# A hybrid attention, long-convolution and mixture-of-experts layer: values projected ahead of the keys, key blocks between the first score steps

### What is the reference?

```python
def trunk_layer(x, cond, lp, attend):
    sh1, sc1, gt1, sh2, sc2, gt2 = ada_mod(cond, lp['w_ada'], lp['b_ada'])
    h = rms_norm(x, lp['norm1_g']) * (1.0 + sc1) + sh1
    q, k, v, hy = split_projection(h @ lp['w_in'])
    att = attend(q, k, v)
    hyo = hyena_mixer(hy, lp)
    merged = jnp.concatenate([rms_norm(att, lp['gnorm_att']), rms_norm(hyo, lp['gnorm_hyena'])], axis=-1)
    x = x + gt1 * (merged @ lp['w_out'])
    h2 = rms_norm(x, lp['norm2_g']) * (1.0 + sc2) + sh2
    x = x + gt2 * hier_moe(h2, lp)
    return x, k, v
```

### Which lines change?

The values are projected before the keys. `ada(2, 1)` follows `ada(2, 0)` directly, `ada(2, 2)` follows the second value tile, and `ada(2, 3)` the last one. The key projection is cut into its four blocks: two before the first scores, one in step 0 and one in step 1. The load order, slots and scratch places of the weights follow. The reload of x (on SyncE) and the loads of the gate rows `gt1` (on GpSimd) now wait for the last key block; a root of the Hyena norm is taken before the steps. In `FILL`, five output-product groups move one step earlier or more, and step 14 has none.

```diff
-FILL = {2: [("wh", 0, 0)], 3: [("wh", 1, 0)], 4: [("wh", 2, 0)], 5: [("wh", 3, 0)], 6: [("wh", 0, 1)],
+FILL = {1: [("wh", 0, 0)], 2: [("wh", 1, 0)], 3: [("wh", 2, 0)], 4: [("wh", 3, 0)], 5: [("wh", 4, 0)], 6: [("wh", 0, 1)],
...
-        12: [("wa", 1, 1), ("h2", 0)], 13: [("wh", 3, 1)], 14: [("wh", 4, 0)], 15: [("wa", 2, 0)],
+        12: [("wa", 1, 1), ("h2", 0)], 13: [("wh", 3, 1)], 15: [("wa", 2, 0)],
...
+KEYS_IN = {-1: (0, 1), 0: (2,), 1: (3,)}
+NEW_KEYS_STEP = 1
...
-         (("win", WQ), 1), (("tables",), 3), (("ada", 1, 3), 2), (("win", WK), 2), (("ada", 2, 0), 1), (("win", WV), 1),
-         (("ada", 2, 1), 3), (("ada", 2, 2), 2), (("ada", 2, 3), 3), (("wout", 0), 1), (("wout", 1), 2)]
+         (("win", WQ), 1), (("tables",), 3), (("ada", 1, 3), 2), (("win", WV), 2), (("ada", 2, 0), 1), (("ada", 2, 1), 3),
+         (("win", WK), 1), (("ada", 2, 2), 3), (("ada", 2, 3), 3), (("wout", 0), 2), (("wout", 1), 1)]
...
-            full(sp, "V", NT - 1)
+            full(sp, "kp", 1)
             sp.dma_start(x, a["x"].rearrange("(t p) n -> p t n", p=P)).then_inc(in_x, 16)
...
-            have(pool, "kp", 1)
-            pool.wait_ge(m_out[0], 64)
-            for c in range(2):
-                rows_of(gt1[:, c, :], c, 2, gt1_in)
             for v in range(-1, STEPS):
                 if v == 1:
-                    have(pool, "V", NT - 1)
+                    have(pool, "kp", 1)
+                    pool.wait_ge(m_out[0], 64)
+                    for c in range(2):
+                        rows_of(gt1[:, c, :], c, 2, gt1_in)
                     pool.wait_ge(m_out[1], 64)
...
+            for t in range(NT):
+                drain(act.copy(V[:, t, :], b[:, :]), "V", t)
+                if t < 4:
+                    win_high(act, 5, t)
...
+                if i == 1:
+                    dve.wait_ge(gt1_in, 32)
...
-            dve.wait_ge(gt1_in, 32)
             dve.wait_ge(in_small, 80)
...
             ada(2, 0)
-            project(("k",), ("kp",), 4)
             ada(2, 1)
+            for t in range(NT):
+                b = open_bank("V", t)
+                close(split_group(b[:, :], [(input_parts(k, t * P, (t + 1) * P), win_parts(4, k, 0, 512))
+                                            for k in range(KT)], 4 if t == 0 else None))
+                if t == 1:
+                    ada(2, 2)
...
-            ada(2, 2)
             ada(2, 3)
...
             for v in range(-1, STEPS):
+                for cb in KEYS_IN.get(v, ()):
+                    project_block(("k",), ("kp",), 5, cb)
                 if v + 1 < PAIRS * NT:
                     scores(v + 1)
+                if v == NEW_KEYS_STEP:
+                    new_keys()
```

More of the change, by code:

```diff
@@ L165, in psum_jobs @@
     add(("ada", 1), "dve", 7)
[L166 to L176, removed]
+    for cb in range(CB):
+        add(("q", cb), "act")
+        if cb % 2:
+            add(("qp", cb // 2), "act")
+    for cb in range(CB):
+        add(("inv", cb), "dve")
+    add(("invp",), "dve")
     for t in range(NT):
         add(("V", t), "act")
+    add(("hst",), "dve")
     add(("ada", 2), "dve", 7)
-    add(("nk",), "act")
     for v in range(-1, STEPS):
+        for cb in KEYS_IN.get(v, ()):
+            add(("k", cb), "act", 4 + cb % 2)
+            if cb % 2:
+                add(("kp", cb // 2), "act", 6)
         if v + 1 < PAIRS * NT:
@@ L184, in psum_jobs @@
                 add(("s", u), "dve", u % 2)
+        if v == NEW_KEYS_STEP:
+            add(("nk",), "act", 6)
         if stat_of(v) is not None:
@@ L242 @@
 ESLOT = [1, 2, 0, 3, 4, 5]
-PROJ = [(w, CHUNK[("win", w)]) for w in HY + [WQ, WK, WV]]
+PROJ = [(w, CHUNK[("win", w)]) for w in HY + [WQ, WV, WK]]
 WIN_KB = [[167, 171, 133.5, 125], [182, 186, 190, 194], [167, 171, 140, 178],
-          [188, 192, 167, 171], [178, 182, 188, 192], [0, 4, 8, 12]]
+          [188, 192, 167, 171], [0, 4, 8, 12], [178, 182, 188, 192]]
 HYROW = range(3)
@@ L347, in program @@
         sq = at(167, CB, TOK)
-        t1 = at(0, 2, TOK)
+        t1 = at(178, 2, TOK)
         QT, KTt = at(134.75, CB, TOK), at(124.5, CB, TOK)
@@ L1074, in _, with turned_out @@
             act.wait_ge(sets_ok, 1)
[L1075 to L1082, removed]
+            def turned_out(ch, dst, scale, cb):
+                b = full(act, ch, cb)
+                drain(act.activation(dst[:, cb, 0:FRONT], b[:, 0:FRONT], ACT.Copy, scale=scale), ch, cb)
+                if cb % 2:
                     b = full(act, ch + "p", cb // 2)
@@ L1085, in _ @@
                                          scale=scale), ch + "p", cb // 2)
[L1086 to L1096, removed]
+            for cb in range(CB):
+                turned_out("q", QT, -DH ** -0.5, cb)
+            act.wait_ge(y_ok, 3)
+            for r in range(4):
+                win_high(act, 4, r)
+            have(act, "ada", 1)
+            store_rows(1)
+            load_bias(2)
+            act.dma_start(g2row, a["g2r"]).then_inc(g2row_in, 16)
+            hyena_gain()
+            have(act, "invp")
+            act.dma_start(cv, a["cv"]).then_inc(in_ctx, 16)
             for t in range(NT):
@@ L1099, in _ @@
                 drain(act.copy(V[:, t, :], b[:, :]), "V", t)
-            b = full(act, "nk")
-            drain(act.copy(nkb, b[:, :]), "nk")
-            have(act, "nk")
+                if t < 4:
+                    win_high(act, 5, t)
+            have(act, "V", NT - 1)
             act.dma_start(outs["v"], V[:, CT, :]).then_inc(kv_out, 16)
-            act.dma_start(outs["k"], nkb).then_inc(kv_out, 16)
+            act.wait_ge(hrt, 1)
+            act.activation(ss[:, 6, :], ss[:, 5, :], ACT.Sqrt, scale=1.0 / CH, bias=epsb[:, :]).then_inc(hy_rt, 1)
             act.wait_ge(g2_done, 1)
@@ L1137, in last_x1_square @@
                                scale=1.0 / 32.0, accum_out=dst).then_inc(done, 1)
-            act.wait_ge(hrt, 1)
-            act.activation(ss[:, 6, :], ss[:, 5, :], ACT.Sqrt, scale=1.0 / CH, bias=epsb[:, :]).then_inc(hy_rt, 1)
             for v in range(-1, STEPS):
+                for cb in KEYS_IN.get(v, ()):
+                    turned_out("k", KTt, 1.0, cb)
                 if v + 1 < PAIRS * NT:
@@ L1144, in _ @@
                         exps(u)
+                if v == NEW_KEYS_STEP:
+                    bk = full(act, "nk")
+                    drain(act.copy(nkb, bk[:, :]), "nk")
+                    have(act, "nk")
+                    act.dma_start(outs["k"], nkb).then_inc(kv_out, 16)
                 b = v // PAIRS - 1
@@ L2071, in input_parts, with project_block @@
                 return hTh[:, k, lo:hi], hTl[:, k, lo:hi]
+            def project_block(job, jobp, c, cb):
+                rest = TOK - FRONT
+                weights = [win_parts(c, k, cb * P, (cb + 1) * P) for k in range(KT)]
+                b = open_bank(*job, cb)
+                close(split_group(b[:, 0:FRONT], [(weights[k], input_parts(k, 0, FRONT)) for k in range(KT)],
+                                  c if cb == 0 else None))
+                bp = open_bank(*jobp, cb // 2)
+                ins = split_group(bp[:, cb % 2 * rest:(cb % 2 + 1) * rest],
+                                  [(weights[k], input_parts(k, FRONT, TOK)) for k in range(KT)])
+                if cb % 2:
+                    close(ins)
             def project(job, jobp, c):
-                rest = TOK - FRONT
                 for cb in range(CB):
[L2077 to L2085, removed]
+                    project_block(job, jobp, c, cb)
             def project_first():
@@ L2156, in _, with new_keys @@
             close(ins)
[L2157 to L2160, removed]
-            ada(2, 2)
-            ada(2, 3)
[L2163 to L2170, removed]
+            ada(2, 3)
+            def new_keys():
+                have(pe, "kp", 1)
+                b = open_bank("nk")
+                for cb in range(CB):
+                    ins = turn(b[:, cb * P:(cb + 1) * P], KTt[:, cb, LAT:TOK])
+                close(ins)
             def scores(v):
@@ L2174, in scores @@
                 kts = key_tiles(b)
+                if b == 0:
+                    have(pe, "k", pair)
+                elif v == PAIRS:
+                    have(pe, "kp", 1)
                 for u in heads(v):
@@ L2270, in _ @@
             pe.wait_ge(in_small, 80)
+            pe.wait_ge(in_ctx, 32)
             for v in range(-1, STEPS):
+                for cb in KEYS_IN.get(v, ()):
+                    project_block(("k",), ("kp",), 5, cb)
                 if v + 1 < PAIRS * NT:
                     scores(v + 1)
+                if v == NEW_KEYS_STEP:
+                    new_keys()
                 if stat_of(v) is not None:
```

### Where does the old version spend its time?

One profiled execution on the slowest core, in us unless ns is written; L12 is line 12 of the kernel. 1 busy time (PEld: TensorE's weight loads), 2 busy tenths in 40 slices (PEclk: granted clock), 3 DMA queues, 4 the chain that ended last, 5 costly groups with the idle time before them and its releaser, 6 DMA issues.

```text
span 755.1 us, 10721 instructions
## 1 busy us (share of the span) xinstructions
PE 708.1 (94%) x3842; PEld 536.3 (71%) x3842; DVE 535.3 (71%) x837; ACT 411.7 (55%) x623; POOL 109.5 (15%) x165
## 2 busy tenths in 40 slices
PE   5899999989999989999999389999999999999994
PEld 2368898949999855555554268888888888888863
DVE  3463616299633026666656888999999999999997
ACT  4762532341233024545542476888888888877933
POOL 2000000000033007554221100111111111111000
PEclk9999999999999989999999689999999999999998
DMA  8991135032368559700019888999999999999663
GB/s 325 417 391 59 66 158 195 3 139 96 141 142 230 227 197 392 194 2 29 2 46 361 289 325 289 351 369 378 380 384 393 388 372 398 384 367 378 237 254 142
DMA packets 81442, 186.73 MB, mean 247 GB/s; under 512 B 9140, under 2 KB 19540, under 8 KB 78196
## 3 DMA queue, kind: packets, MB, share of 16 engines
q1 hardware_dynamic: 73188, 167.10, 60.7%
q0 software_dynamic: 6448, 16.86, 6.8%
q10 hardware_dynamic: 1760, 2.17, 0.9%
HBM read 173.63 MB, written 18.38 MB: 254 GB/s over the span
## 4 chain that ended last, share of the span: by engine, by line
PE 84%; DVE 7%; DMA 4%; SPq 2%; ACT 2%; issue 2%; ACTq 0%; POOLq 0%; DVEq 0%
PE bank L2054 55%; PE bank L1947 13%; PE bank L1956 6%; DMA slot<-in_w_ada 3%; PE bank L1967 2%; PE bank L2208 2%; PE bank L2186 1%; PE bank L2179 1%; DVE WL L1751 1%; PE bank L2017 1%; DVE big L1885 1%; SPq L653 1%; DVE big L1895 1%; DVE big L1890 1%; PE bank L2004 1%
## 5 line engine op out<-in xcount | busy, mean ns | idle before, releaser
L1751 DVE TENSOR_TENSOR WL<-slot,WH 128x1024 fp32r<-128x1024 f32 x188 | 219.2, 1220 | 8.6 <-ACT WH L1205 7.7
L1205 ACT CAST WH<-slot 128x1024 fp32r<-128x1024 f32 x188 | 183.5, 1058 | 1.4 <-PE bank L2054 1.4
L2054 PE MATMUL bank<-WH,xgTh 128*128 128x512 f32 x256 | 102.6, 401 | 3.1 <-DVE xgTl L1743 3.1
L2054 PE MATMUL bank<-WH,xgTl 128*128 128x512 f32 x256 | 101.2, 395 | 0.0
L2054 PE MATMUL bank<-hTh,WP 128*128 128x384 f32 (+1 forms) x320 | 99.8, 312 | 0.0
L2054 PE MATMUL bank<-hTl,WP 128*128 128x384 f32 (+1 forms) x320 | 98.7, 308 | 0.0
L2054 PE MATMUL bank<-hTh,WL 128*128 128x384 f32 (+1 forms) x320 | 98.7, 308 | 0.0
L2054 PE MATMUL bank<-WL,xgTh 128*128 128x512 f32 x248 | 97.2, 392 | 0.0
L1947 PE MATMUL bank<-slot,big 128*128 128x512 f32 (+1 forms) x224 | 87.7, 539 | 0.1
L1956 PE MATMUL bank<-ident,big 128*128 128x128 f32 x424 | 61.3, 285 | 6.8 <-DMA big<-h_scratch,big 4.8
L1947 PEld LDWEIGHTS bank<-slot,big 128*128 128x128 f32 x224 | 40.9, 190 | 35.1 <-issue 33.1
(11 more groups left out here) (282 smaller groups left out, 1082.2 us busy)
## 6 DMA issues: line engine op xcount, KB each, us to landing
slot<-in_w_down SPq DMA_DIRECT2D x16, 2048.0 KB, 15.7
slot<-in_w_up SPq DMA_DIRECT2D x15, 2048.0 KB, 16.4
slot<-in_w_gate SPq DMA_DIRECT2D x13, 2048.0 KB, 16.1
slot<-in_w_ada SPq DMA_DIRECT2D x12, 2048.0 KB, 13.2
slot<-in_w_in SPq DMA_DIRECT2D x6, 2048.0 KB, 21.5
y_scratch<-dftp SPq DMA_DIRECT2D x1, 5120.0 KB, 40.2
big<-y_scratch SPq DMA_DIRECT2D x10, 512.0 KB, 7.5
slot<-in_w_out SPq DMA_DIRECT2D x2, 2048.0 KB, 14.7
```

The lines of the kernel that those rows point to most:

```text
L1205: act.copy(WH[:, high_half(w, s), r, :], quarter(n, s, w, r)).then_inc(high_ok[w], 1)
L1751: dve.tensor_tensor(quarter_low(n, s, w, r), quarter(n, s, w, r), WH[:, high_half(w, s), r, :].bitcast(F32), ALU.subtract).then_inc(low_ok ...
L2054: ins = pe.matmul(out, l[u], r[v], start=first and i == 0, stop=last and i == 2)
```

### How fast was the old version?

| quantity | value |
|---|---|
| median of 3 timed runs | 757.82 us (757.72 to 758.85) |
| profiled execution's own time | 756.85 us |
| its span | 755.1 us |
| TensorE (PE) busy | 708.1 us, 94% |
| VectorE (DVE) busy | 535.3 us, 71% |
| ScalarE (ACT) busy | 411.7 us, 55% |
| mean granted TensorE clock | 0.974 of full speed |
| chain that ended last, by engine | PE 84%, DVE 7%, DMA 4% |

### What was expected?

The prediction took TensorE to bound the kernel around the change. It added 15 us of stalls and 2 us of low clock, less 5.3 us for the filled gap, about +11.5 us: 769 us, range 762 to 775.

### Faster or slower?

Change in run time: +1.8%.

The changed kernel takes 770.96 us (median of 4 runs, 770.13 to 772.97) where the kernel before takes 758.34 us (757.72 to 759.27): a ratio of 1.0177, 95% interval 1.0156 to 1.0199, about 13 us slower. The profiled execution took 772.97 us, the slowest of the four.

The account below looks back on a forecast made before the run.

Parts of the forecast that it names:

- the wait for the gate rows: At attention: gate rows and the reload of x start behind the last key block and may hold attention up; no size.
- the first stall: After the inverse transform: piece (2,1)'s slot is free only near 209.5 us, while TensorE wants the piece at 213.0 us.
- piece (2,2) land near 241 us: Behind the key weights' load: 2.1 MB more at measured rates lands it near 241 us; TensorE would want it at 225.8.
- about 15 us of stalls: TensorE between inverse transform and attention: pieces (2,1) and (2,2) together cost about 15 us of stalls.
- 2 us for the low clock: TensorE behind the stalls on the two adaLN pieces: 2 us added for the low clock.
- The filled gap: Where attention starts: key blocks remove about 2.75 us of idleness and some 2.5 us of half-clock work, about 5.3 us.
- moving them changes no amount of work: Output groups in the attention steps: moving them earlier changes no amount of work; no term in the sum.
- The forecast's strongest rival: Both pieces land before TensorE wants them, leaving only the filled gap: 752.5 us; faster by over 0.2% given 0.07.

### Why was the prediction right, and which of its terms were off?

The prediction was 769 us (762 to 775), the measured time 770.96 us: 12.6 us were added where about 11.5 had been forecast (its terms add up to 11.7). The main cause is the one it named: the second and third of the last group's four adaLN weight pieces, (2,1) and (2,2), are wanted by TensorE before their 2 MB can land. TensorE stood still for 13.5 us in two waits (6.5 and 7.0 us) and lost some 4 us more to half clock behind them. With the three later pieces moved apart and the rest of the change kept (only the store of the adaLN rows moves along), the kernel took 753.17 us, 0.72% less than the kernel before, and its trace has neither wait. What the prediction left out of its sum is the wait for the gate rows.

- **The slot sets the first stall.** The prediction had piece (2,1) go into the slot of the transform tables, be requested only when the inverse transform is done with these tables, and be wanted by TensorE some 3.5 us later. The trace shows 10.0 us from issue to landing, 6.5 us of it a wait. With the loads of the attention's bias tables held back until the third value tile, it landed after 7.9 us and a wait of 4.3 us was left: request and demand are too close even without these loads.
- **The queue sets the second.** The prediction had piece (2,2) land near 241 us, from the bytes that the stretch had moved before. It landed at 243.3 us, in an execution that ran 1.45 us late already, so 241.9. This step counted bytes at measured rates rather than taking a landing time, and held to a microsecond. In the profiled execution with the bias tables held back, the key weights landed in 10.2 us instead of 23.8 and the second wait was gone; the median of that kernel's ten runs was 761.80 us, and six of them took some 5 us longer than the profiled one. The Trainium skill, "DMA: Bandwidth & Descriptors", section "Queues, rings and completion order", says that each DMA engine goes round between the queue rows it has work for, packet by packet, while descriptors of one ring are taken in order. The traces agree as far as they go: beside loads from GpSimd's queue the key weights of SyncE's queue took over twice as long, and piece (2,2) came in behind the key weights that were issued before it. How the engines switch between queues no run here shows.
- **Idle time and low clock came to the sum forecast, but split otherwise.** The prediction had about 15 us of stalls and 2 us for the low clock. Its 15 us were the landing of (2,2), near 241 us, less the time at which TensorE would have wanted it, 225.8 us; this delay holds the slow work behind the first stall as well as idle time, so the 2 us only had to cover the low clock behind the second. Measured, the delay was 15.9 us: 13.5 us of waits, 1.8 us for piece (2,1), which took 3.69 us instead of 1.85, and 0.6 us for the two value tiles behind it, which took 11.7 us (224.6 to 236.3) instead of the 11.1 us of the kernel with the pieces apart. Piece (2,2) then took 3.40 us instead of 1.85, 1.6 us more. That is 17.5 us against 17 forecast. So the stalls as idle time were put too high and the low clock too low, and the two offset each other. The granted clock of the stretch after the first stall was 0.50, the 1.2 GHz level, after 6.5 us without a product. The Trainium skill, "TensorE: Matmul & The Clock Gate", section "What's actually happening", has the clock follow how busy the array was recently; the row agrees.
- **The filled gap was sized right.** The prediction took 5.3 us off for the gap in front of the first scores. These now meet a busy TensorE at full clock. With the pieces moved apart, the section from the inverse to the step behind attention was 3.9 us shorter than before, with 1.5 us of a new wait in it: 5.4 us, as a difference of two traces.
- **The late gate rows were put at nothing.** The prediction said that these loads may hold attention up, but its sum has no term for them. TensorE waited 1.4 us: the rows that scale the first output group are requested only behind the last key block and land some 11 us later (11.1 us in the trace with the pieces apart), and VectorE, which waits for them, frees the score banks late. The earlier output groups run into this wait. The prediction was right that moving them changes no amount of work, but the first of them now comes before its gate rows. With the old table of groups the wait is gone and the trace is 1.8 us shorter from the last key block on, which the timed runs (768.60 us, ratio 1.0156, interval 1.0118 to 1.0193, against 1.0177) neither confirm nor exclude.
- **The other side.** The forecast's strongest rival, both pieces landing in time, would have given 752.5 us, 5.3 us less than before. When the pieces are wanted later the kernel takes 753.17 us, 3.7 us less than the kernel before in the same runs; the 1.5 us for the gate rows account for most of the rest. The rival's condition did not hold.

The measured terms come together: 17.5 us for the stalls and the low clock and 1.5 us for the gate rows, less 5.4 us, are 13.6 us; the section grew by 13.4 us. The last two terms come from one difference of traces, 3.9 us, so what this sum tests is the 17.5 us, against the 17.3 us that went when the pieces were moved apart.

### What carries over to other kernels?

When work is taken from between two uses of a ring of buffers, look up which loads that work was hiding: the time from the event that frees a slot to the next use of that slot must hold a whole load, at the rate that the stretch really moves. Count the bytes of all queues in the stretch, loads of other engines too, before believing a median landing time. And a filled gap is worth its own length only if the filler was not already filling another one: here the keys left the place where they covered two loads.

### What did the runs show of the hardware that was not expected?

- With the eight bias-table loads (1.5 MB) held back until they ran mostly on their own, they kept the DMA engines over 80% busy while only 125 to 134 GB/s moved, against about 400 GB/s for weight loads. Beside the weights they stretched the 2 MB load of the key weights from 10.2 to 23.8 us. What makes them slow was not tested.
- The wait of 1.4 us at the scores left the granted clock at 1.00 (310 to 320 us), while the waits of 6.5 and 7.0 us brought it down to 0.50.
